# Three of the eight score blocks of each head pair moved to other steps of the sweep

### What does this kernel compute?

```python
for start in range(0, s_, Q_BLOCK):          # 8 blocks of 128 queries
    end = start + Q_BLOCK
    z = jnp.einsum('bqhd,bkhd->bhqk', q[:, start:end], k[:, :end]).astype(jnp.float32) * scale
    ...
    log_not = jnp.where(strict, jax.nn.log_sigmoid(-z), 0.0)
    tail = lax.cumsum(log_not, axis=3, reverse=True) - log_not
    weights = jnp.where(strict, jnp.exp(jax.nn.log_sigmoid(z) + tail), 0.0)
    outs.append(jnp.einsum('bhqk,bkhd->bqhd', weights.astype(v.dtype), v[:, :end]))
```

### What was edited?

Of each pair the blocks of 768, 512 and 384 keys, which were in steps 6, 17 and 20, are issued in steps 8, 19 and 21, which hold a group of value products. The other five blocks, the transposes, the values and the projection pieces keep their steps.

```diff
-Z_TICKS = (0, 3, 6, 14, 17, 20, 23, 25)
+Z_TICKS = (0, 3, 8, 14, 19, 21, 23, 25)
 BLOCK_TICK = {3: 6, 2: 17, 1: 23, 0: 27}
 PER_PAIR = 30
 NTICK = PAIRS * PER_PAIR
```

### What did one profiled run look like?

One profiled execution on the slowest core, in us unless ns is written; L12 is line 12 of the kernel. 1 busy time (PEld: TensorE's weight loads), 2 busy tenths in 40 slices (PEclk: granted clock), 3 DMA queues, 4 the chain that ended last, 5 costly groups with the idle time before them and its releaser, 6 DMA issues.

```text
span 1304.0 us, 16439 instructions
## 1 busy us (share of the span) xinstructions
PE 1278.3 (98%) x6120; PEld 1013.1 (78%) x6120; DVE 847.0 (65%) x1006; ACT 513.2 (39%) x792; POOL 232.7 (18%) x157
## 2 busy tenths in 40 slices
PE   7999999999999999999899999999999999999997
PEld 6777777777876888888788787878787787888886
DVE  5546646646498447525777676768676768677864
ACT  5435545457664126113434242423242323233441
POOL 0000000062300003510311111111111121212117
PEclk9999999999999999999999999999999999999999
DMA  6101101000004122100121111111121102011113
GB/s 239 50 32 38 40 21 49 32 34 17 1 17 145 50 81 81 58 24 23 59 65 49 49 49 48 64 32 64 48 66 47 64 32 64 32 65 33 59 60 124
DMA packets 22804, 71.94 MB, mean 55 GB/s; under 512 B 2528, under 2 KB 2784, under 8 KB 22752
## 3 DMA queue, kind: packets, MB, share of 16 engines
q1 hardware_dynamic: 22752, 71.22, 15.9%
HBM read 67.02 MB, written 4.19 MB: 55 GB/s over the span
## 4 chain that ended last, share of the span: by engine, by line
PE 73%; DVE 9%; issue 2%; ACT 2%; DMA 2%; DVEq 0%; SPq 0%; ACTq 0%
PE ps L734 12%; PE ps L736 12%; PE ps L735 12%; PE ps L1093 9%; PE ps L1095 9%; PE ps L1094 9%; PE ps L812 1%; PE ps L829 1%; DVE conv_ff L1936 1%; PE ps L788 1%; ACT conv_ff L1513 1%; DMA down_raw<-u_down 1%; DVE w_lo L602 1%; PE ps L1131 1%; PE ps L1133 1%
## 5 line engine op out<-in xcount | busy, mean ns | idle before, releaser
L734 PE MATMUL ps<-x_hi,w_hi 128*128 128x512 f32 x336 | 140.0, 417 | 8.1 <-DVE x_lo L1684 7.1
L1093 PE MATMUL ps<-mix_hi,w_hi 128*128 128x512 f32 x352 | 140.0, 398 | 3.3 <-DVE partial L1967 3.3
L1095 PE MATMUL ps<-mix_hi,w_lo 128*128 128x512 f32 x352 | 139.9, 397 | 0.0
L1094 PE MATMUL ps<-mix_lo,w_hi 128*128 128x512 f32 x352 | 139.7, 397 | 0.0
L736 PE MATMUL ps<-x_hi,w_lo 128*128 128x512 f32 x336 | 133.2, 396 | 0.0
L735 PE MATMUL ps<-x_lo,w_hi 128*128 128x512 f32 x336 | 133.2, 396 | 0.0
L1988 DVE TENSOR_TENSOR acc<-acc,ps 128x512 f32<-128x512 f32 x144 | 96.0, 684 | 54.3 <-PE ps L736 53.3
L2241 POOL TENSOR_TENSOR weight_sums<-raw 128x512 f32<-128x512 f32 x22 | 32.1, 1457 | 483.2 <-DMA raw<-u_up 483.2
L734 PE MATMUL ps<-h_hi,w_hi 128*128 128x512 f32 x288 | 114.7, 398 | 1.5 <-DVE acc L1988 1.5
L736 PE MATMUL ps<-h_hi,w_lo 128*128 128x512 f32 x288 | 113.9, 396 | 0.0
L735 PE MATMUL ps<-h_lo,w_hi 128*128 128x512 f32 x288 | 113.9, 395 | 0.0
(11 more groups left out here) (268 smaller groups left out, 2733.5 us busy)
## 6 DMA issues: line engine op xcount, KB each, us to landing
raw<-u_up SPq DMA_DIRECT2D x44, 512.0 KB, 3.3
raw<-u_in SPq DMA_DIRECT2D x22, 512.0 KB, 3.3
down_raw<-u_down SPq DMA_DIRECT2D x38, 256.0 KB, 2.8
x_stage<-u_x SPq DMA_DIRECT2D x8, 512.0 KB, 7.8
raw<-u_out SPq DMA_DIRECT2D x8, 512.0 KB, 3.3
x_nat<-x_nat SPq DMA_DIRECT2D x8, 512.0 KB, 3.2
raw<-u_gate SPq DMA_DIRECT2D x8, 512.0 KB, 3.2
out<-o_norm SPq DMA_DIRECT2D x7, 512.0 KB, 2.6
```

The lines of the kernel that those rows point to most:

```text
L734: mm(dst, w_hi, x_hi, start=first, stop=False)
L1093: mm(dst, w_h[:, k], t_h[:, kt, :], start=fresh and kt == 0, stop=False, skip_group_check=True)
L1094: mm(dst, w_h[:, k], t_l[:, kt, :], start=False, stop=False, skip_group_check=True)
L1095: last = mm(dst, w_l[:, k], t_h[:, kt, :], start=False, stop=kt == 3, skip_group_check=True)
```

### What were the times without the change?

| what | value |
|---|---|
| time, median of 3 runs | 1308.34 us (1306.91 to 1311.1) |
| profiled execution | 1305.79 us, span 1304.0 us |
| TensorE matmul busy | 1278.3 us, 98% |
| VectorE busy | 847.0 us, 65% |
| ScalarE busy | 513.2 us, 39% |
| GpSimd busy | 232.7 us, 18% |
| granted TensorE clock | 0.997 of full speed |

### Did it help?

Slower: a run takes 0.68% more time than it did.

The changed kernel takes 1316.2 us, the median of 6 runs (1316.11 to 1319.46), beside 1308.16 us before: ratio 1.0068, 95% interval 1.0058 to 1.0079, about 8 us slower. The profiled execution took 1319.46 us and is the longest of the six, and that of before (1305.79 us) is shorter than every other run of before, so differences of the two traces come out larger (13.7 us of span) than the difference of the medians.

The account below looks back on a forecast made before the run. The matrix engine, busy 98% of the span, was taken as the bound in the sweep. Pairs 2.1 + 2.1 + 0.5, less 1.0 saved, gave +3.7 us, +3.2 after absorption: 1311.5 us, between 1307 and 1316.

Parts of the forecast that it names:

- the mechanism and the size in pairs one and two: Sweep, pairs one and two: blocks sharing a step with a value group finish weights late; waits of 0.75 and 1.4 us, 2.1 per pair.
- only 0.5 us remains: Third pair, steps 21 and 22: one more projection piece there leaves only 0.5 us of the pair's waits.
- the saving: Matrix engine, 9 moved blocks: each directly ahead of a value group spares a shape change of about 0.1 us, about 1 us.
- part of which later small waits should absorb: Later small waits of the matrix engine should absorb part of the +3.7 us sum, leaving +3.2 us.
- The strongest way to a slowdown: All three pairs: VectorE's convolution taps push ahead of the scans, all six waits reach 1.4 us or more; 1316 us.

### Why was the prediction wrong: the third pair was priced like the first?

The forecast was +3.2 us (1311.5 us, between 1307 and 1316), most likely inside 0.3%; the change costs 8 us (1316.2 us beside 1308.16, ratio 1.0068). The loss has two halves. In pairs one and two the moved blocks end too late for the next score block, which costs about 4 us, as forecast. In the third pair ScalarE's table loads hold up the moved 512-key block; TensorE stands still for 3.78 us and runs at half clock behind it, which costs about 4 us more where the forecast had 0.5.

**Right: the mechanism and the size in pairs one and two.** The prediction took the time from ScalarE's copy of a step to the last weights product of the block in that step, put it behind the value group that now comes first, and compared it with the start of the next score block, which must wait for that product. It gave waits of 0.75 and 1.4 us per pair; the trace after shows 0.88 and 1.36. The chain lengths it used, 5.4 and 4.49 us, came out as 5.43 and 4.47. With the new steps in these two pairs alone the kernel was 4.8 us slower (ratio 1.0032, 1.0021 to 1.0044); the sweep of its profiled execution was 4.2 us longer.

**Wrong, and the step that failed: "only 0.5 us remains" in the third pair.** The prediction put the two waits of a pair, at steps 21 and 23, at 2.1 us and let 0.5 of them remain in the third, because steps 21 and 22 there hold one more projection piece. That much fits: the third pair has no wait at step 23. But the time from a block's issue to its weights was carried over from the first pair without a look at what else ScalarE does in the third. There, in step 18, ScalarE computes a softplus: three activations of 0.24 us, each behind a table load of 1.28 us, and a fourth load ahead of the next sigmoid. Before, the 512-key block stood in step 17 and had its sigmoids ahead of them (at 301.93, the first load at 305.49). In step 19 they come behind: TensorE issued the block at 310.60, the first sigmoid began 5.77 us later at 316.37, and the next block waited 3.78 us. This is the main cause of the miss, and it was shown three ways. With the three activations replaced by copies, before which no load stands in the trace, the first sigmoid came 2.89 us sooner after the issue (2.88 us instead of 5.77), the wait fell by the same 2.89 us, from 3.78 to 0.89, and the time fell from 1316.2 to 1312.78 us. With the 512-key block of that pair alone put back to step 17, loads in place, TensorE waited 0.3 us in that stretch and the kernel took 1311.8 us (beside 1308.39 before). And the kernel before without the loads took 1307.26 us, the same as with them (1307.82 us; ratio 1.0, 0.9991 to 1.001): they cost nothing while the 512-key block stood ahead of them.

**Not foreseen: the wait costs more than its length.** In the 3.78 us in which TensorE stood still its granted clock fell from 1.00 to 0.50 of 2.4 GHz, and the matmuls behind it ran at 1.2 GHz for about 6 us: the value group took 1.98 us instead of 1.08. The second half of the third pair was 6.3 us longer in the profiled execution (56.63 us instead of 50.36), 3.78 of it the wait and the other 2.5 us mostly this. It varies: with the new steps in the third pair alone, behind the same wait, the half-clock stretch was about 3 us and the second half 5.0 us longer. The waits of 0.88 and 1.36 us left the clock at 1.00.

**Too large: the saving.** A score block that stands directly ahead of a value group spares TensorE a change of operand shape; that was to give back 1.0 us over 9 blocks. Pair one was 2.1 us longer with 2.24 us of waits, pair two 1.8 with 2.23; without the table loads the second half of pair three was 0.7 us longer (51.02 instead of 50.36) with 0.89 us of wait. The differences leave some 0.7 us in all.

**Wrong: "part of which later small waits should absorb".** The traces show nothing absorbed: each wait of TensorE behind the sweep is as long as before, to within 0.03 us, or longer. In three of the profiled executions with new steps one of them was 1 us longer (told in the last section).

**The strongest way to a slowdown** was put at 1316 us, nearly the measured time, but by VectorE's convolution taps in all three pairs. That was the wrong engine, so the nearness is luck: in pairs one and two VectorE stood idle 0.95 to 1.66 us before the first scan of the 512- and the 384-key block, until ScalarE's sigmoid was done, and the third pair's delay was ScalarE's too. In sum: the first two pairs cost about 4 us as forecast, the third about 4 more instead of 0.5. By the medians the softplus costs 3.4 us of that; the 4.4 us that came back with the 512-key block put back include the 0.89 us of wait that stays without the loads.

What the Trainium skill says here: the page "ScalarE: Activation LUTs", section "Table sets: the hidden batching unit", advises to batch activations by table set, and notes that exp and ln share one set. The trace agrees that the switch is what costs (1.28 us beside 0.24 for the work), but shows a load before each of Exp, Ln and Exp, so sharing a set was not used here.

### What carries over to other kernels?

When a task is moved to another step, look at every repetition of the schedule on every engine of its chain, and not only at the first: a one-time job of another engine (here 6 us of ScalarE with four table loads for 0.7 us of work) may stand between the old and the new place. Take what stands ahead of the task in the queue of the slowest engine of the chain, from both places, and count table loads as work. And where the bounding engine would stop for several us, expect that it may run at half clock afterwards, as it did here behind 3.78 us, and add that to the price.

### What did the runs show of the hardware?

One wait in the MLP is 1 us longer in some executions, by which of two engines goes first. Timelines of VectorE and GpSimd, before and after:

```profile
638.91 1.82 POOL L2241 TENSOR_TENSOR weight_sums<-raw 128x512 f32<-128x512 f32 x1 [10.74 <-DMA raw<-u_up]
638.92 0.68 DVE L602 TENSOR_TENSOR w_lo<-raw,w_hi 128x512 fp32r<-128x512 f32 x1
```

```profile
650.63 1.28 POOL L2241 TENSOR_TENSOR weight_sums<-raw 128x512 f32<-128x512 f32 x1 [10.68 <-DMA raw<-u_up]
650.71 1.75 DVE L602 TENSOR_TENSOR w_lo<-raw,w_hi 128x512 fp32r<-128x512 f32 x1
```

Before, both began within 0.01 us, VectorE's subtraction took 0.68 us and GpSimd's sum 1.82. After, GpSimd began 0.08 us ahead, took 1.28 us, and VectorE's took 1.75; TensorE, which waits for VectorE's next additions, waited 4.34 us instead of 3.26. The Trainium skill, page "SBUF — State Buffer", section "SBUF: two separate sides", says that a GpSimd instruction and a VectorE instruction with two SBUF inputs share one pair of ports, and that the one that starts first holds it for its whole instruction; these rows agree, though they cannot tell which of the two starts 0.01 us apart was the first. The longer wait also showed with the new steps in pairs one and two alone and in the change without the softplus, and not in the other three experiments. Why the order fell so in these executions, how often it does, and what it adds to the medians stays open: only the profiled executions show it.

The clock falls behind this wait too, in the kernel before as well. Before, behind 3.26 us, the granted clock was 0.50 from 642 to 644 us and 1.00 again from 646; after, behind 4.34 us, it was 0.50 from 652 to 658. So the half-clock stretch behind the sweep's wait of 3.78 us is not a peculiarity of the score blocks.

Table loads run back to back: each load took 1.28 us and the activation behind it began within 0.03 us of its end (309.93 and 1.28, then 311.23).
